# The mixer's output projection computed as seven block products

### What is the reference?

```python
for l in range(DEPTH):
    h = rms_norm(x, norm_mix[l])
    proj = h @ w_in[l]
    att = window_attention(q, k, v, sinks[l])
    sgu = spatial_gating(u, gv, w_s[l], b_s[l])
    x = x + jnp.concatenate([att, sgu], axis=-1) @ w_o[l]
    h = rms_norm(x, norm_ffn[l])
    x = x + jnp.square(jax.nn.relu(h @ w_up[l])) @ w_down[l]
return rms_norm(x, norm_final)
```

### Which lines change?

The output projection also becomes seven block products, with the MLP's `product` and `last_products` at `q = -1`: 168 matmuls in each layer in place of 192. The mixed features are written as four blocks `mixed_at` (A11, A21, A12, A22); A11 and A22 are factors as they are, and VectorE forms five differences, each split by ScalarE (high) and VectorE (low) in the order of use. Weight blocks are loaded as for `w_down`, eight tiles by an accumulating DMA, through slots 0 to 3 and two new ones (`rawm`) laid over `kt` and `vt`. `low_by_vector` gives VectorE five of the low parts, and GpSimd keeps nine. The token order after the mixer becomes 2, 3, 0, 1, with the closing order of the layer's end (`close_stage`). The PSUM banks are declared in pairs, and `add_both` now adds both banks of a product in one instruction of 128 x 1024, in the MLP too, where two of 128 x 512 stood (the last three products of a stage stay by tiles).

```diff
-RAW_SLOTS = 8
+RAW_SLOTS = 10
 B11, B12, B21, B22 = range(4)
 PRODUCT_SLOT = (0, 2, 4, 4, 0, 6, 2)
+WO_SLOT = (0, 2, 0, 0, 8, 2, 0)
 PRODUCT_BLOCKS = ((B11, B21), (B22, B12), (B12,), None, (B11, B12), (B21,), (B22, B21))
-MIX_LOADS = (5, 5, 6, 6, 0, 0, 0, 0)
-QUARTER_LOADS = (4, 4, 4, 4, 1, 1, 1, 1)
+MIX_LOADS = (6, 6, 6, 6, 0, 0, 0, 0, 1, 1)
+QUARTER_LOADS = (4, 4, 4, 4, 1, 1, 1, 1, 0, 0)
+WO_LOADS = {0: 4, 1: 5, 2: 5, 4: 1, 5: 6, 6: 6}
+WO_ADDS = (2, 2, 1, 1, 0, 0, 0, 0, 1, 1)
 QUARTER_ADDS = 2
 QUARTER_ROWS = 2 * KC
-LAYER_ROWS = MLP_POS + QUARTERS * QUARTER_ROWS
-MIX_PAIRS = ((4, 5), (6, 0), (1, 2), (3, 7))
+MLP_ROW = WO_POS + KC
+LAYER_ROWS = MLP_ROW + QUARTERS * QUARTER_ROWS
+WO_PAIRS = (1, 0, 2, 3, 1, 2, 3)
+WO_READ_BEFORE = {M6: M3, M5: M2, M7: M1}
 C_ORDER = (0, 2, 1, 3)
+ATTEND_ORDER = (2, 3, 0, 1)
 NORMS = 2 * DEPTH + 1
...
+WO_LOW_BY_VECTOR = (down_pos(-1, M2, 1), down_pos(-1, M1, 0), down_pos(-1, M1, 1), down_pos(-1, M5, 0), down_pos(-1, M7, 0))
...
             qt = sbm("qt", [P, NCH, 4, CHUNK])
-            vband = sbm("vband", [P, NCH, P])
-            band = sbm("band", [P, 4, NCH, P])
+            gv = sbm("gv", [P, NT, SEQ])
             ut = sbm("ut", [P, 4, SEQ])
-            gv = sbm("gv", [P, NT, SEQ])
             pp = sbm("pp", [P, 2, SEQ])
             sq = sbm("sq", [P, 2, SEQ])
-            kt = sbm("kt", [P, CHUNK + SEQ])
-            vt = sbm("vt", [P, CHUNK + SEQ])
+            sbm("rest_1", [P, D])
+            band = sbm("band", [P, 4, NCH, P])
+            vband = sbm("vband", [P, NCH, P])
+            mixed_at = sbm("mixed_at", [P, 4, PAIRS, HALF])
+            differ = sbm("differ", [P, 2, PAIRS, HALF])
+            with ExitStack() as gating:
+                kt = gating.enter_context(nc.sbuf_tensor("kt", [P, CHUNK + SEQ], F32))
+                vt = gating.enter_context(nc.sbuf_tensor("vt", [P, CHUNK + SEQ], F32))
+            rawm = sbm("rawm", [P, 2, D])
         fhi = sb("fhi", [P, FACTORS, PAIRS, HALF], F32R)
         flo = sb("flo", [P, FACTORS, PAIRS, HALF], F32R)
         hid = sb("hid", [P, A21 + 1, HALF])
         z = sb("z", [P, 2, SEQ])
...
-        banks = [ctx.enter_context(nc.psum_tensor(f"bank{i}", [P, 512], F32)) for i in range(8)]
+        bank_pairs = [ctx.enter_context(nc.psum_tensor(f"bank_pair{i}", [P, 2, 512], F32)) for i in range(4)]
+        banks = [bank_pairs[i // 2][:, i % 2, :] for i in range(8)]
...
             def load_block(l, q, r, g):
-                if r in (M3, M4):
+                if q < 0 and r in (M3, M4):
+                    wait_low(sp, nth(l, WO_POS - 4 + WO_SLOT[r] + g))
+                elif q < 0 and r == M6:
+                    sp.wait_ge(sgu_ready, l * 4 + 4)
+                elif q < 0:
+                    wait_low(sp, nth(l, down_pos(q, {M2: M3, M5: M4, M7: M1}[r], g)))
+                elif r in (M3, M4):
                     wait_low(sp, nth(l, up_pos(q, 4 + PRODUCT_SLOT[r] + g)))
                 elif r in (M6, M7):
                     wait_low(sp, nth(l, down_pos(q, M3 if r == M6 else M4, g)))
                 elif q == 0:
-                    sp.wait_ge(w_used, nth(l, wo_pos(1, 3)) + 1)
+                    sp.wait_ge(w_used, nth(l, down_pos(-1, M7, 1)) + 1)
                 else:
                     wait_low(sp, nth(l, down_pos(q - 1, M1 if r == M2 else M5, g)))
-                load(block_row(l, q, PRODUCT_BLOCKS[r][0], g), PRODUCT_SLOT[r] + g)
+                load(block_row(l, q, PRODUCT_BLOCKS[r][0], g), product_slot(q, r) + g)
...
             for l in range(DEPTH):
-                for pos in range(2 if l == 0 else 0, MLP_POS):
+                for pos in range(2 if l == 0 else 0, WO_POS - 1):
                     low(nth(l, pos))
+                for g in range(2):
+                    add_block(l, -1, M3, g)
+                low(nth(l, WO_POS - 1))
+                for g in range(2):
+                    add_block(l, -1, M4, g)
+                for r in (M3, M4):
+                    for g in range(2):
+                        low(nth(l, down_pos(-1, r, g)))
+                low(nth(l, down_pos(-1, M2, 0)))
+                for r in (M6, M7):
+                    for g in range(2):
+                        add_block(l, -1, r, g)
+                    if r == M6:
+                        for g in range(2):
+                            low(nth(l, down_pos(-1, M6, g)))
+                low(nth(l, down_pos(-1, M5, 1)))
+                low(nth(l, down_pos(-1, M7, 1)))
...
             def product_banks(l, q, r, k):
-                if r in READ_BEFORE:
-                    pe.wait_ge(x_added, added_down(l, q, READ_BEFORE[r], k))
+                if q < 0 and r == M3:
+                    pe.wait_ge(gelu_ready, l * 8 + 6)
+                elif q < 0 and r == M4:
+                    pe.wait_ge(gelu_ready, l * 8 + 8)
+                elif q < 0 and r in (M2, M1):
+                    pe.wait_ge(att_copied, l * 4 + 4)
+                elif r in (READ_BEFORE if q >= 0 else WO_READ_BEFORE):
+                    p = READ_BEFORE[r] if q >= 0 else WO_READ_BEFORE[r]
+                    pe.wait_ge(x_added, added_block(l, q, p, k, adds_of(p) - 1))
                 else:
                     pe.wait_ge(relu_ready, (l * QUARTERS + q) * KC + 2 * PRODUCTS[r][1] + k + 1)
+            def mixed_factor(l, r, j):
+                if r == M3 and j in (0, PAIRS - 1):
+                    pe.wait_ge(a11_lo, l * 2 + (2 if j else 1))
+                elif r == M4 and j == 0:
+                    pe.wait_ge(a22_lo, l + 1)
+                elif r > M4 and j == 0:
+                    pe.wait_ge(differ_lo, l * 5 + r - M4)
...
-                    else:
-                        pe.wait_ge(att_lo, l * 4 + 4)
-                pe.wait_ge(gelu_ready, l * 8 + 8)
-                mixed_half(l, mixed)
-                pe.wait_ge(att_lo, l * 4 + 4)
-                mixed_tiles(l, lambda t: turn(2 * l + 1, t - 1) if t else None)
-                early, late = slice(0, HALF), slice(HALF, SEQ)
+                for r in (M3, M4, M2, M1, M6):
+                    product(l, -1, r)
+                last_products(l, -1, lambda i: turn(2 * l + 1, i - 1) if i else None)
...
-                def product_high(pr):
-                    act.wait_ge(sgu_ready, l * 4 + (pr + 1))
-                    act.copy(ahi[:, 4 + pr, :], sq[:, pr % 2, :]).then_inc(sgu_hi, 1)
-                def attended_high(b):
-                    act.wait_ge(pv_filled, l * 4 + (b + 1))
-                    act.copy(ahi[:, 0:4, tok(b)].rearrange("p t (n q) -> p t n q", n=2),
-                             bank(l, 4 + b)[:, :].rearrange("p (n t q) -> p t n q", n=2, t=4)).then_inc(att_hi, 1)
+                def a11_high(part):
+                    chunks = slice(0, 3) if part == 0 else slice(3, 4)
+                    act.wait_ge(sgu_ready, l * 4 + chunks.stop)
+                    act.copy(fhi[:, 0, chunks, :], mixed_at[:, 0, chunks, :]).then_inc(a11_hi, 1)
+                def attended(i):
+                    b = ATTEND_ORDER[i]
+                    act.wait_ge(pv_filled, l * 4 + (i + 1))
+                    act.copy(mixed_at[:, 2 + b // 2, :, tok(b % 2)].rearrange("p t (n q) -> p t n q", n=2),
+                             bank(l, 4 + b)[:, :].rearrange("p (n t q) -> p t n q", n=2, t=4)).then_inc(att_copied, 1)
+                def a22_high():
+                    act.wait_ge(att_copied, l * 4 + 2)
+                    act.copy(fhi[:, 1, :, :], mixed_at[:, 3, :, :]).then_inc(a22_hi, 1)
...
                 take_turned(2)
                 take_turned(3)
-                product_high(2)
+                a11_high(0)
                 gelu_square(7)
-                attended_high(0)
+                attended(0)
                 tanh(7)
-                attended_high(1)
-                attended_high(2)
-                attended_high(3)
-                product_high(3)
-                hi(18)
+                attended(1)
+                a22_high()
+                attended(2)
+                attended(3)
+                a11_high(1)
+                hi(down_pos(-1, M2, 0))
                 act.activation(root[:, :], eps[:, 0:1], ACT.Sqrt)
-                for g in range(1, 4):
-                    hi(wo_pos(1, g))
-                def close_mixer(norm, first):
-                    for t in range(NT):
-                        if t:
-                            turned_high(norm, t - 1)
-                        squares(norm, t)
-                        if t == 1:
-                            high(first)
-                        if t == 2:
-                            high(first + 1)
-                            high(first + 2)
-                    high(first + 3)
-                    turned_high(norm, NT - 1)
-                    high(first + 4)
+                difference_high(M2)
+                hi(down_pos(-1, M2, 1))
+                difference_high(M1)
+                hi(down_pos(-1, M1, 0))
+                hi(down_pos(-1, M1, 1))
+                difference_high(M6)
```

(192 more changed lines are left out.)

120 lines of the change are left out of this document (37 added, 83 removed).

### What does the profiler show before the change?

One profiled execution on the slowest core, in us unless ns is written; L12 is line 12 of the kernel. 1 busy time (PEld: TensorE's weight loads), 2 busy tenths in 40 slices (PEclk: granted clock), 3 DMA queues, 4 the chain that ended last, 5 costly groups with the idle time before them and its releaser, 6 DMA issues.

```text
span 964.1 us, 11765 instructions
## 1 busy us (share of the span) xinstructions
PE 952.1 (99%) x4624; PEld 789.8 (82%) x4624; DVE 629.3 (65%) x822; ACT 487.0 (51%) x735; POOL 195.9 (20%) x122
## 2 busy tenths in 40 slices
PE   8999999999999999999999999999999999999996
PEld 5888789888888888888888888898888888888885
DVE  5675523679459558756948752446966784695586
ACT  5566424653554464355455663355445535544553
POOL 2554215110110010011147434231001001100100
PEclk9999999999999999999999999999999999999998
DMA  9332114975883875687244322079377568838832
GB/s 294 139 110 88 52 58 144 244 158 158 250 185 92 263 185 118 212 219 153 88 137 139 102 67 79 32 234 243 91 265 184 119 186 234 182 99 247 193 82 88
DMA packets 42648, 149.74 MB, mean 155 GB/s; under 512 B 5857, under 2 KB 5985, under 8 KB 42593
## 3 DMA queue, kind: packets, MB, share of 16 engines
q1 hardware_dynamic: 33088, 114.84, 35.3%
q0 software_dynamic: 9216, 33.56, 19.9%
q10 hardware_dynamic: 288, 0.59, 0.2%
HBM read 146.87 MB, written 2.10 MB: 155 GB/s over the span
## 4 chain that ended last, share of the span: by engine, by line
PE 93%; DVE 3%; ACT 1%; DMA 1%; issue 1%; POOL 0%; SPq 0%; DVEq 0%
PE bank L485 16%; PE bank L487 16%; PE bank L486 16%; PE bank L482 14%; PE bank L484 14%; PE bank L483 14%; DVE xt L1328 1%; PE bank L507 1%; DVE wlo L1073 1%; PE bank L626 1%; DMA xt<-x_in 1%; PE bank L661 1%; PE bank L671 1%; PE bank L652 1%; ACT z L809 0%
## 5 line engine op out<-in xcount | busy, mean ns | idle before, releaser
L485 PE MATMUL bank<-xhi,wlo 128*128 128x512 f32 (+1 forms) x720 | 271.7, 377 | 0.0
L487 PE MATMUL bank<-xlo,whi 128*128 128x512 f32 (+1 forms) x720 | 270.1, 375 | 0.0
L486 PE MATMUL bank<-xhi,whi 128*128 128x512 f32 (+1 forms) x720 | 270.0, 375 | 0.0
L796 ACT ACTIVATE whi<-raw 128x1024 fp32r<-128x1024 f32 x172 | 181.3, 1056 | 131.8 <-PE bank L484 113.0
L456 POOL TENSOR_TENSOR wlo<-raw,whi 128x1024 fp32r<-128x1024 f32 x52 | 140.1, 2706 | 213.1 <-ACT whi L796 213.1
L482 PE MATMUL bank<-wlo,fhi 128*128 128x512 f32 x448 | 174.5, 389 | 0.0
L484 PE MATMUL bank<-whi,flo 128*128 128x512 f32 x448 | 174.3, 389 | 0.0
L483 PE MATMUL bank<-whi,fhi 128*128 128x512 f32 x448 | 174.3, 389 | 0.0
L1073 DVE TENSOR_TENSOR wlo<-raw,whi 128x1024 fp32r<-128x1024 f32 x120 | 145.6, 1226 | 25.8 <-ACT whi L796 25.8
L463 POOL DMA_DIRECT2D raw<-weights_in x64 | 55.4, 866 | 512.1 <-DMA raw<-weights_in 503.0
L487 PEld LDWEIGHTS bank<-xlo,whi 128*128 128x128 f32 x720 | 135.6, 188 | 24.6
(11 more groups left out here) (108 smaller groups left out, 957.4 us busy)
## 6 DMA issues: line engine op xcount, KB each, us to landing
raw<-weights_in SPq DMA_DIRECT2D x172, 512.0 KB, 4.1
raw<-weights_in POOLq DMA_DIRECT2D x64, 512.0 KB, 6.8
rawx<-weights_in SPq DMA_DIRECT2D x32, 512.0 KB, 6.8
xt<-x_in SPq DMA_DIRECT2D x4, 512.0 KB, 8.3
gbc<-gains_in SPq DMA_DIRECT2D x4, 512.0 KB, 5.1
out_t<-xt SPq DMA_DIRECT2D x3, 512.0 KB, 2.6
gbc<-gains_in ACTq DMA_DIRECT2D x1, 512.0 KB, 5.7
wst<-ws_in SPq DMA_DIRECT2D x2, 256.0 KB, 6.9
```

What stands on the lines that cost most here:

```text
L485: pe.matmul(o, wlo[:, s, wc], hi[:, tokens], start=first, stop=False)
L486: pe.matmul(o, whi[:, s, wc], hi[:, tokens], start=False, stop=False)
L487: return pe.matmul(o, whi[:, s, wc], lo[:, tokens], start=False, stop=last)
L796: act.activation(whi[:, n % SLOTS, :], raw_at(slot), ACT.Copy).then_inc(whi_ready, 1)
```

### What were the times without the change?

| | before |
|---|---|
| median of 3 runs (lowest to highest) | 966.22 us (966.1 to 966.28) |
| profiled execution: its time / its span | 966.15 / 964.1 us |
| TensorE matmul busy | 952.1 us (99%) |
| VectorE busy | 629.3 us (65%) |
| ScalarE busy | 487.0 us (51%) |
| GpSimd busy | 195.9 us (20%) |
| chain that ended last: TensorE / VectorE | 93% / 3% |
| matmuls of the output projection, both layers | 384 |
| mean granted TensorE clock | 0.997 |

### What did the forecast say?

The prediction took TensorE to bound the kernel where the change acts: 966.2 - 10.9 (matmuls removed) + 7.2 (new waits) = 962.5 us, between 956 and 970 us, with chance 0.54 for faster by over 0.2%.

### Did it help?

Change in run time: +1.7%.

| | before | after |
|---|---|---|
| median (lowest to highest) | 966.17 us (966.1 to 966.28) | 982.39 us (981.87 to 983.17) |
| ratio, 95% interval | | 1.0168 (1.0151 to 1.0186) |
| span of the profiled execution | 964.1 us | 980.1 us |
| TensorE matmul busy, matmuls | 952.1 us, 4624 | 950.5 us, 4576 |
| VectorE busy, instructions | 629.3 us, 822 | 693.4 us, 774 |

The kernel became 16.2 us slower. These lines of the page after (busy time and share, and instructions) show the shape: fewer matmuls and fewer instructions of VectorE, and yet 64 us more of busy time there.

What follows compares the result with a forecast made beforehand.

Steps and rivals of the forecast that it cites:

- Matmuls saved: Output projection: 24 matmuls fewer in each layer, 48 x 0.228 = 10.9 us, counted in full because TensorE bounds there.
- 0.4 us of waits for GpSimd: Output projection before the change: nearly the only wait of a projection there, 0.4 us in the whole run.
- VectorE's list, the step that failed: Before the sixth product: some 20 operations of about 1.2 us, 24 us; list just full, first low part about 1 us late.
- The seventh product's weights: Accumulating loads issued behind the fifth product's second low part; 10 to 11 us needed, some 7 us there.
- The new waits: TensorE in the output projection: 3.6 us of new waits in each layer, 7.2 us in all.
- at worst 6.5 us: Lateness at the fifth, sixth and seventh products adds up instead of overlapping, in each layer; the time ends at 968.3 us.
- The adds over two banks: Two-bank adds relieve VectorE, which TensorE does not wait for, so they were given no gain.

### Why was the prediction wrong?

**Main cause.** VectorE's subtractions with two inputs in SBUF did not run beside a GpSimd subtraction that reads SBUF; they waited until it had ended. In each layer's projection the change put 17 such operations on VectorE's list, mixed with adds from PSUM, and among them the low parts of weights that TensorE needs; five GpSimd subtractions (low parts of other weight tiles) stayed beside them. Four of these blocked VectorE for 7.6 us in each layer, and the fifth for 0.1 and 0.5 us. With two GpSimd memsets of the tile in place of each of the five subtractions, everything else as in the kernel after, the time fell from 982.39 to 965.75 us: 16.6 us, where the whole loss was 16.2 us. Cutting the five subtractions to 32 of 1024 columns gave the same, 966.1 us, though GpSimd was then busy for 0.25 us instead of 1.97 us for each tile. The blocks explain that the kernel became slower; that it did not become faster even without them has a second cause, told last in this section.

The Trainium skill, "SBUF — State Buffer", section "Who interferes with whom", says that a VectorE instruction with two SBUF inputs contends with a GpSimd instruction that reads SBUF, but not with one that only writes it, and that one with at most one SBUF input, outside the two-port modes, does not. It calls the port pair that the two engines share an exclusive lock, and says of VectorE's two-port modes that whoever issues first holds it for the whole instruction while the other fully blocks. The traces agree with the rule, and show the same full block for two SBUF inputs: 3.35 us in place of 1.22 beside a GpSimd subtraction of 2.34 us that had started 0.06 us earlier, 1.22 us beside GpSimd's memsets, and no delay for an add with one operand in PSUM.

**Matmuls saved: right in number.** The forecast took 48 matmuls at 0.228 us, 10.9 us, and 48 fewer are in the profile (4576 for 4624). TensorE's busy time fell by less: from 952.1 to 950.5 us, in part since some matmuls ran at a lower clock (below), to 944.1 us with GpSimd's memsets, and to 942.5 us when VectorE's own five low parts in each layer were cut to 32 columns as well. What the last 1.3 us up to 10.9 are was not traced. The forecast also read 0.4 us of waits for GpSimd as one of the projection; it lies in the first 100 us of the run, and the projections before had no wait at all.

**VectorE's list, the step that failed.** The forecast said 20 operations of about 1.2 us before the sixth product, 24 us, list just full, and had no term for GpSimd working beside them. From the first difference at 112.73 us to the low part at 141.87 us they took 29.1 us. With GpSimd's memsets in place of its subtractions the same stretch runs from 112.26 to 135.97 us, 23.7 us, as counted. So the count and the durations were right and the term that was missing is the blocking: 5.4 us in this stretch, 7.6 us in the whole list. The rows that the forecast priced it from could not show it: 1226 ns was the mean of 120 low parts of which none was blocked (their maximum is 1239 ns). The trace of the kernel before has one case elsewhere, in a group of 16 with a median of 1285 ns, and GpSimd's row beside it:

```profile
L1060 DVE SCALAR_TENSOR_TENSOR hid<-xt,rr,gbc x16: 1283/1285/2293, 8.1 to 629.1; 128x1024 f32<-128x1024 f32 x16
```

```profile
18.22 6.13 POOL L456 TENSOR_TENSOR wlo<-raw,whi 128x1024 fp32r<-128x1024 f32 x2 [17.35 <-ACT whi L796]
```

The first line gives minimum, median and maximum. The 2.29 us one starts at 19.79 us, two SBUF inputs, while GpSimd's low parts run from 18.22 us on. A maximum of nearly twice the median in such a group, with the other engine busy beside it, was the sign to follow.

**The seventh product's weights, a term that did not bind.** The forecast had the accumulating loads, high part and low part of the seventh product come some 4 us late. GpSimd issued those loads at 137.41 us, behind the fifth product's second low part as said (ScalarE released that one after the fourth difference, not the fifth as the forecast had it); but ScalarE had written the first high part by 143.85 us (the last of the three from 140.67 us on), and VectorE took it up only at 148.60 us. Its list set the time, not the load. TensorE waited 3.0 us there, so the size was near the forecast's by luck, for another reason.

**The new waits, mis-sized.** The forecast was 3.6 us in each layer, and at worst 6.5 us: 1.5 us at the fifth product, 1 at the sixth, 4 at the seventh. The profile shows 9.6 us in the first layer and 8.7 us in the second. In the first they were 2.6 us at the fifth product, 1.6 at the sixth, 3.0 at the seventh and 2.4 us at the closing of the stage (norm and turned tiles), for which the forecast had no term. TensorE also lost time within its work: after the idle stretch of 134.57 to 137.52 us seven matmuls followed each other at 0.43 us instead of 0.23 us, which is 1.4 us, and the second layer has two such stretches of about 1.6 us each.

**The adds over two banks: right.** They were given nothing, and alone, in the MLP of the kernel before, they made 965.35 us from 966.09 us, ratio 0.9992 (0.9983 to 1.0002).

**Where the 10.9 us went.** Without the blocks (GpSimd's memsets) the time is 965.75 us and not 955.3 us (the time before less 10.9 us), so something else eats the gain, and the forecast of 962.5 us would still have been some 3 us short. The waits there are 11.0 us, 8.1 us more than before, where the forecast had 7.2 us; 2.8 us of them are at the closing of the stage. The rest is TensorE's busy time, which fell by 8.0 us and not by 10.9. Cutting VectorE's own five low parts in each layer to 32 columns as well gave 959.34 us, 6.4 us less. So the forecast's picture of an overfull list is right for this part: unblocked, the length of the list eats most of the gain.

### What carries over to other kernels?

Before moving work onto VectorE, list which of its operations read two SBUF operands and which GpSimd instructions that read SBUF will run in the same stretch; add GpSimd's remaining duration to each that can meet one. Look at the maximum of a group and not only at its mean. And where matmuls are traded for elementwise work, compare that work's whole list with the shorter time of the matmuls above it: here 5.5 us saved in each layer had no room for it, even unblocked.

### What did the runs show of the hardware?

- The block lasts to the end of GpSimd's subtraction, and VectorE then needs 1.07 us more: the ends stand 1.07, 1.07 and 1.09 us apart in three cases, of an operation that takes 1.22 us alone.
- GpSimd is held as well when VectorE was first. Its subtraction at 112.26 us met a VectorE subtraction of two SBUF tiles that ran on for 0.56 us, and took 2.81 us; the one at 142.75 us met one that ran on for 0.33 us, and took 2.57 us; others here took 2.34 to 2.40 us.
- An add of VectorE with one input in PSUM is not blocked: two of 128x1024 took 2.34 us beside GpSimd's subtraction at 146.47 us.
- GpSimd's memset of 128x1024 float32 took 0.95 us, does not block VectorE's subtractions and is not slowed by them.
- TensorE's granted clock fell after some of the idle stretches within the projection. Rows of windows of the kernel after (window in us and its length, then PE, PEld, DVE, ACT and POOL busy with instructions, granted clock, DMA share, GB/s):

```profile
134.00:139.00 5.00, 2.44 (x9) 1.68 (x8) 5.00 (x4) 1.05 (x2) 3.87 (x3) 0.89 0.03 4
139.00:144.00 5.00, 3.90 (x12) 2.77 (x11) 5.00 (x5) 4.01 (x4) 1.42 (x2) 0.77 1.02 184
```

The matmuls at 0.43 us ran at the lower of the two levels, 1.2 GHz, those at 0.23 us at 2.4 GHz. In the second layer the matmuls after a wait of 2.56 us, from 616.59 us on, kept 0.23 us; after the next two waits, of 2.69 us (to 622.29 us) and 2.63 us (to 629.50 us), they ran at 0.43 us for a while, and the stretches of 623 to 628 and 628 to 633 us show 0.70 and 0.66. All three slow stretches together cost about 4.6 us (the number of steps by 0.43 less 0.23 us), most of the 6.4 us by which TensorE's busy time fell with the memsets. With GpSimd's memsets the granted clock was 1.00 throughout the first layer's projection and 0.997 over the run, as before, so this loss came with the waits.
